# The modulation block of the first attention, placed between value products and scores, and VectorE's copy of its rows one step later

**Profile.** How to read it: one execution, slowest core, us unless ns; L and a number is a source line. 1 busy time by engine, 2 the same in 40 slices (tenths; PEclk the granted TensorE clock), 3 DMA queues, 4 the chain that set the end, 5 groups by cost and what they waited for, 6 DMA issues and landing times.

```text
span 2508.7 us, 28673 instructions
## 1 busy us (share of the span) xinstructions
PE 2052.7 (82%) x11775; PEld 1284.3 (51%) x11775; DVE 760.0 (30%) x1667; ACT 443.6 (18%) x959; POOL 7.0 (0%) x15
## 2 busy tenths in 40 slices
PE   6998899999999999999999998865655566556555
PEld 3544368888747857899877776511111111111111
DVE  3117745555401556685036523100000000001001
ACT  3004534010101446311132221100000000000000
POOL 0000000000000000000000000000000000000000
PEclk9999999999999999999999989977788777787878
DMA  9557771321321531444622326799999999999997
GB/s 380 201 202 282 300 257 34 101 95 52 81 84 39 152 118 35 134 148 116 216 102 84 125 77 234 285 428 428 427 428 428 427 428 427 428 428 428 427 428 309
DMA packets 180737, 614.95 MB, mean 245 GB/s; under 512 B 26144, under 2 KB 121632, under 8 KB 146688
## 3 DMA queue, kind: packets, MB, share of 16 engines
q1 hardware_dynamic: 179792, 610.38, 62.4%
q0 software_dynamic: 816, 2.76, 0.4%
HBM read 612.06 MB, written 1.05 MB: 244 GB/s over the span
## 4 chain that ended last, share of the span: by engine, by line
PE 60%; DMA 34%; DVE 4%; ACT 1%; issue 1%; SPq 0%; DVEq 0%; ACTq 0%
PE ps L378 58%; DMA ring<-in_expert_w_up 12%; DMA ring<-in_expert_w_gate 10%; DMA ring<-in_expert_w_down 10%; DMA ring<-in_ab_w_in 1%; PE ps L799 1%; DVE ST L834 0%; DVE X L746 0%; DVE AR L745 0%; ACT AR L852 0%; ACT AR L864 0%; DVE H L697 0%; DVE AR L886 0%; PE ps L528 0%; DVE ps L833 0%
## 5 line engine op out<-in xcount | busy, mean ns | idle before, releaser
L378 PE MATMUL ps<-ring,AR 128*32 128x256 f32 (+2 forms) x4336 | 578.6, 634 | 348.5 <-DMA ring<-in_expert_w_gate 126.4
L378 PEld LDWEIGHTS ps<-ring,AR 128*32 128x32 f32 (+1 forms) x4336 | 196.3, 136 | 707.0 <-issue 243.8
L378 PE MATMUL ps<-H,ring 128*128 128x256 f32 (+2 forms) x2240 | 513.1, 387 | 7.6 <-ACT H L683 5.1
L378 PEld LDWEIGHTS ps<-H,ring 128*128 128x128 f32 x2240 | 403.1, 191 | 104.1 <-issue 55.7
L378 PE MATMUL ps<-AR,ring 128*128 128x256 f32 (+2 forms) x1548 | 358.8, 390 | 3.9 <-DVE AR L989 2.9
L378 PEld LDWEIGHTS ps<-AR,ring 128*128 128x128 f32 x1548 | 273.4, 191 | 84.4 <-issue 53.1
L378 PE MATMUL ps<-AR 128*128 128x128 f32 (+6 forms) x1200 | 175.0, 340 | 19.7 <-ACT AR L852 8.6
L2216 DVE TENSOR_TENSOR AR<-AR,ps 128x512 f32<-128x512 f32 x16 | 11.0, 687 | 576.3 <-PE ps L378 576.3
L378 PEld LDWEIGHTS ps<-AR 128*128 128x128 f32 (+3 forms) x1200 | 128.7, 184 | 48.8 <-issue 40.2
L2227 DVE TENSOR_TENSOR AR<-ps,X 32x256 f32<-32x256 f32 x64 | 26.9, 420 | 282.1 <-PE ps L378 280.4
L2202 ACT ACTIVATE AR<-ps 128x512 f32<-128x512 f32 x16 | 9.6, 597 | 528.5 <-PE ps L378 528.4
(11 more groups left out here) (284 smaller groups left out, 1408.4 us busy)
## 6 DMA issues: line engine op xcount, KB each, us to landing
ring<-in_expert_w_gate SPq DMA_DIRECT2D x64, 2048.0 KB, 23.3
ring<-in_expert_w_down SPq DMA_DIRECT2D x64, 2048.0 KB, 23.1
ring<-in_expert_w_up SPq DMA_DIRECT2D x61, 2048.0 KB, 23.3
ring<-in_ada_w SPq DMA_DIRECT2D x36, 2048.0 KB, 10.6
ring<-in_ffn_w SPq DMA_DIRECT2D x44, 1024.0 KB, 7.6
ring<-in_w_in SPq DMA_DIRECT2D x12, 2048.0 KB, 7.9
ring<-in_ffn_w SPq DMA_DIRECT2D x16, 1408.0 KB, 7.1
ring<-in_ab_w_in SPq DMA_DIRECT2D x4, 2048.0 KB, 16.0
```

The costliest lines, as they stand in the source:

```text
L378: m = nc.tensor.matmul(out_, lhsT=lhsT, rhs=rhs, start=start, stop=stop)
```

**Starting point.**

- time, median of 3: 2514.73 us (2508.41 to 2514.92)
- the profiled execution: time, span: 2511.16 us, 2508.7 us
- TensorE matmul (PE) busy: 2052.7 us, 82%
- VectorE (DVE) busy: 760.0 us, 30%
- ScalarE (ACT) busy: 443.6 us, 18%
- chain that ended last: PE 60%, DMA 34%, DVE 4%, ACT 1%
- HBM read: 612.06 MB

**Reference program.**

```python
sc_x = jax.nn.silu(c)
sc_c = jax.nn.silu(c_ctx)
for l in range(DEPTH):
    mx = (sc_x @ ada_w[l] + ada_b[l]).reshape(bsz, 6, 1, d)
    mc = (sc_c @ ada_w[l] + ada_b[l]).reshape(6, d)
    hx = modulate(rmsnorm(x, norm_g[l, 0]), mx[:, 0], mx[:, 1])
    hc = modulate(rmsnorm(ctx, norm_g[l, 0]), mc[0], mc[1])
    ...
```

```python
def diff_attend(q, kv_parts, lam):
    scale = q.shape[-1] ** -0.5
    logits = [jnp.einsum('bqhmd,bkhmd->bmhqk', q, k).astype(F32) * scale for k, _ in kv_parts]
    probs = joint_softmax(*logits)
    outs = [jnp.einsum('bhqk,bkhd->bqhd', (p[:, 0] - lam * p[:, 1]).astype(v.dtype), v)
            for p, (_, v) in zip(probs, kv_parts)]
    return functools.reduce(jnp.add, outs)
```

**Modification.** In the first attention's step TensorE does the block beside it (the sums of the differential heads' norm, modulation transposes and jobs) ahead of the scores of step i + 3 instead of behind them. VectorE does its block beside ahead of the copy of the outputs of step i - 2. VectorE's copy of the modulation rows moves from turn 8 to turn 9 of eight, their transposes from turn 9 to 11, and the copy of the turned columns from turn 10 to 12; the turns behind the last step go to 52 instead of 50. The second attention has nothing beside it.

```diff
--- before.py
+++ after.py
@@ -572,18 +572,18 @@
             return range(3 * i // 2, 3 * (i + 1) // 2)
 
         def pe_ada_beside(pe, i):
-            n, G = i // 2, (i - 9) // 8
-            if i % 8 == 1 and 0 <= G < 6:
+            n, G = i // 2, (i - 11) // 8
+            if i % 8 == 3 and 0 <= G < 6:
                 pe_ada_turn(pe, 1 + G // 3, G % 3)
             if i % 2 and n < 24:
                 pe_ada_job(pe, 1 + n // 12, n % 12)
 
         def dve_ada_beside(c, i):
-            G = (i - 8) // 8
-            if i % 8 == 0 and 0 <= G < 6:
+            G = (i - 9) // 8
+            if i % 8 == 1 and 0 <= G < 6:
                 dve_ada_rows(c, 1 + G // 3, G % 3)
-            G = (i - 10) // 8
-            if i % 8 == 2 and 0 <= G < 6:
+            G = (i - 12) // 8
+            if i % 8 == 4 and 0 <= G < 6:
                 dve_ada_turned(c, 1 + G // 3, G % 3)
 
 
@@ -818,10 +818,10 @@
                     self.pe_turn(pe, i)
                     if i:
                         self.pe_values(pe, i - 1)
+                    if self.pe_beside:
+                        self.pe_beside(pe, i)
                     if i + 3 < n:
                         self.pe_scores(pe, i + 3)
-                    if self.pe_beside:
-                        self.pe_beside(pe, i)
                 self.pe_values(pe, n - 1)
 
             def dve_stats(self, c, i):
@@ -899,10 +899,10 @@
                     self.dve_probs(c, i)
                     if i + 2 < n:
                         self.dve_stats(c, i + 2)
+                    if self.dve_beside:
+                        self.dve_beside(c, i)
                     if i >= 2:
                         self.dve_out(c, i - 2)
-                    if self.dve_beside:
-                        self.dve_beside(c, i)
                 for i in range(max(n - 2, 0), n):
                     self.dve_out(c, i)
 
@@ -2315,7 +2315,7 @@
             for t in range(4):
                 freed(pe, ("v", 4, t))
             attn0.pe(pe)
-            for i in range(48, 51):
+            for i in range(48, 53):
                 pe_ada_beside(pe, i)
             for qc in range(4):
                 freed(pe, ("o", ("a", AH - 2, qc)))
```

**After the run.** About level: a run takes 0.28% more time than it did.

The changed kernel took 2519.49 us (median of 20, 2513.07 to 2525.95) against 2512.48 us of the kernel before in the same rounds (median of 20, 2508.41 to 2514.92). The ratio is 1.0028, with a 95% interval of 1.0021 to 1.0035: slower by about 7 us, where 5.5 us less was forecast. In a later session the same kernel stood at 1.0043 (1.0030 to 1.0056). The profile of the changed kernel shown here is of its shortest execution (2513.07 us); a second one stands behind the experiments.

A forecast was written before the change was run, and what follows sets the result against it. TensorE was taken to bound the first attention. Gains of 4 us (waits under the job) and 3.5 us (later copy of rows), less 2 us for later scores, made about 5.5 us less: 2509 us, range 2499 to 2518 us.

The forecast's parts named there:

- TensorE bounds the stage: First attention, a stretch of 163 us: TensorE busy for 138.99 us bounds it, with 24 us of gaps from the loop.
- what is won or lost there reaches the end nearly whole: Stages behind the first attention keep their instructions, so a gain there was claimed to reach the end nearly whole.
- waits for banks would pass under the job: Ahead of first-attention scores: of 12.3 us of TensorE's waits, about 4 us pass under the modulation job moved ahead.
- the later copy of rows frees VectorE from two stalls: First attention: VectorE's two waits for the same step's job, 5.9 us in all, go; worth 3.5 us.
- The charge of 2 us: First-attention steps with a job: scores start up to 1.9 us later; one step of slack absorbs part, 2 us charged.
- The strongest way to the slower side: Delayed scores lengthen about ten loop steps, 14 us more against 5 us gained, near 2524 us; slower by over 0.3%: 0.15.

**Why the prediction was wrong.**

The forecast was 5.5 us less, and the kernel took 7 us more. Main cause: the block that moved ahead of the scores contains, besides the modulation job, the sums of the differential heads' norm. Ahead of the scores these sums take their PSUM bank two takes earlier in a rotation of seven, and the scores of the next step then need that bank before ScalarE's logarithm has read it. In the changed kernel TensorE waited 7.7 us for that logarithm in three places, and not at all in the kernel before. With the sums alone put back behind the scores the loss went from 0.28% (interval 0.21% to 0.35%) to 0.04% (-0.04% to 0.13%), and TensorE's gaps in the stage from 29.5 to 24.3 us.

Beside it stands a second collision, of the modulation job with the later copy of rows, and against the forecast it weighs about as much. In one session the kernel before took 2510.44 us, with the later copy and transposes alone 2505.20 us, and with the job and VectorE's block moved besides 2512.41 us, 7.2 us more. The sums ahead of the scores as well make some 5 us more by the changed kernel's ratio of 1.0028, some 9 us by its 1.0043 of the later session. In another order of steps the split is another one, as the two losses do not add up.

- That TensorE bounds the stage and that what is won or lost there reaches the end nearly whole held roughly: a stage of 155.4 us became 159.4 us in one profiled execution and 162.4 us in another, while the whole span grew by 2.3 and 12.3 us. With the later copy and transposes alone the stage was 9.4 us shorter and the span 5.9 us.
- That waits for banks would pass under the job held, and was sized too small: the waits for exponentials and for copies of outputs fell from 12.3 us to 5.3 us (the first from 9.5 to 0.9 us, the second rose from 2.8 to 4.4 us) where about 4 us was counted on. But it was counted as a gain by itself, and other waits took its place. With the sums and the copy of rows put back and the job ahead of the scores, the kernel was 0.11% faster than before (0.02% to 0.20%), some 3 us.
- That the later copy of rows frees VectorE from two stalls held, and alone in the old order it gave 0.28% (0.16% to 0.39%): 5 us where 3.5 us was counted. The profiled stage shows as much from less busy time of TensorE (127.34 against 132.04 us, at a mean granted clock of 0.98 against 0.95) as from fewer gaps (18.7 against 23.4 us), and the forecast counted gaps only. What failed was to add this term to the other one as if neither touched the other. The copy moved into the step of the next group's first job, which needs the eighth bank that the copy empties. With the job behind the scores that wait was 0.2 us; with the job ahead it was 6.7 us. With the sums put back, copying the rows a turn earlier took the time from 1.0004 to 0.9989 of the kernel before.
- The charge of 2 us for scores that start up to a job's 1.9 us later was the only cost in the sum, and it was aimed at the wrong thing. VectorE's waits for scores did rise, from 18.8 to 30.4 us, but with the sums and the copy of rows put back and the job still ahead of the scores they were 17.0 us. What delayed the scores were the waits of the sums, of the job and of the scores themselves for banks, not the job's 1.9 us. The strongest way to the slower side named this delay, so it pointed to the right side with the wrong cause, and that the time came out on that side does not support it.
- The step that failed: the sum priced the moved block as its job alone. It put at nothing the banks that the block takes, who holds them and which reader has to empty them by then. In their place the trace shows 14.4 us of new waits of TensorE, 7.7 us for the logarithm and 6.7 us for the copy of rows, and its gaps in the stage grew by 6.1 us in all.

TensorE's products kept their order in the waits that were looked at: where the scores stood 2.76 us for the logarithm, the next transposes began at 273.30 us, behind the scores of 272.34 us, though their probabilities were finished at 271.47 us. The Trainium skill's page "PSUM — Partial Sum Buffer", section "Engine vs sequencer instructions", states that matmuls start and complete in program order; the trace agrees, as here the ready transposes waited 1.8 us behind the scores. So a product that waits for a bank holds up all that is listed behind it, ready or not.

Open: how much of the 7 us is the stage's gaps and how much is clock. The gaps grew by 6.1 us, but the stage itself by 3.9 us in one execution and by 6.9 us in the other, and the part from the last long run of products to the end took 989.7 and 992.6 us in these two, for the same instructions. Open too: what the sums cost by their place and what by their bank, as both banks tried there were waited for; and what VectorE's new order and the later transposes do by themselves, as no run undoes either alone.

**What to carry to other kernels.**

Before a block is moved in a loop whose PSUM banks go round, list all that it takes, and for every bank find the take that gets it next and the engine that has to empty it by then; a small part of the block can cost more than the large one gains. When two changes are planned together, look whether one moves a producer and the other its consumer into the same step: the later copy of rows, with its transposes, was worth 5 us in the old order, and the later copy cost about 4 us with the job ahead of the scores and the sums behind. Filler work belongs where the engine waits, but only as far as the banks that it takes are free by then: the sums met a bank of the rotation, and the job met the eighth bank, which is not in the rotation.

**What was not expected of the hardware.**

The same waits cost different times in different executions of one kernel. With equal gaps (29.5 and 29.6 us) TensorE's busy time in the stage was 129.85 us at a mean granted clock of 0.96 and 132.74 us at 0.94. Behind one wait of 2.21 us, 16 products took 1.93 us in one execution and 3.24 us in the other. The stretch from 305 to 325 us had a granted clock of 1.00 in the first, the higher of its two levels (2.4 GHz), and 0.91 in the second, with 0.50, the lower level (1.2 GHz), from 312 to 314 us. In both, the wait of 2.21 us lies in that stretch. The kernel with the fewest gaps in the stage (18.7 us) had the highest clock there (0.98), and the one with the most (32.9 us) the lowest, 0.91; between them the order does not hold, as the kernel before had 23.4 us at 0.95 and the changed kernel 29.5 us at 0.96. The stage with the most gaps:

```profile
191.68:363.37 171.69, 138.75 (x977) 64.56 (x978) 111.58 (x322) 77.55 (x204) 0.00 (x0) 0.91 0.76 283
```

This is the stage of the kernel with sums ahead and another bank: 11.4 us more TensorE time than in the kernel with the later turns alone (127.34 us), for the same products.
